# A per-group pooling map multiplied into the input projection's weights on the chip

**Profiler page.** How to read it: one execution, slowest core, us unless ns; L and a number is a source line. 1 busy time by engine, 2 the same in 40 slices (tenths; PEclk the granted TensorE clock), 3 DMA queues, 4 the chain that set the end, 5 groups by cost and what they waited for, 6 DMA issues and landing times.

```text
span 341.8 us, 8055 instructions; the slowest of 8 cores (335.2 to 341.8 us)
## 1 busy us (share of the span) xinstructions
PE 316.7 (93%) x2378; PEld 200.4 (59%) x2378; DVE 206.0 (60%) x448; ACT 210.3 (62%) x446; POOL 62.8 (18%) x129
## 2 busy tenths in 40 slices
PE   4997699979499999999999999999999999999990
PEld 2345356847355855776577556856677656865650
DVE  1327823798459588767875687355673566046635
ACT  2656884777425775577557757566657557675624
POOL 5535840126002121003000210020000000000002
PEclk9999999999879999999999999999999999999996
DMA  7996999799915945363345032410035002500113
GB/s 135 197 236 139 190 207 207 160 193 230 171 58 169 240 117 153 123 204 31 94 150 144 1 96 76 144 61 3 0 125 153 3 3 77 140 0 2 52 74 123
DMA packets 29227, 39.99 MB, mean 117 GB/s; under 512 B 19553, under 2 KB 20081, under 8 KB 29186
## 3 DMA queue, kind: packets, MB, share of 16 engines
q1 hardware_dynamic: 26594, 31.87, 34.6%
q0 software_dynamic: 2448, 7.08, 13.5%
q10 hardware_dynamic: 144, 0.52, 0.5%
HBM read 33.70 MB, written 8.39 MB: 123 GB/s over the span
## 4 chain that ended last, share of the span: by engine, by line
PE 79%; DMA 8%; issue 3%; ACT 3%; POOL 3%; DVE 2%; DVEq 0%; ACTq 0%; SPq 0%; POOLq 0%
PE bank L625 17%; PE bank L567 15%; PE bank L532 15%; PE bank L645 8%; PE bank L514 8%; PE bank L456 5%; DMA wo<-w_o 4%; DMA xt<-x 3%; PE bank L485 2%; PE bank L496 2%; PE bank L590 2%; DMA xt<-meta 1%; PE bank L507 1%; PE bank L542 1%; PE bank L464 1%
## 5 line engine op out<-in xcount | busy, mean ns | idle before, releaser
L763 ACT ACTIVATE pTb<-bank 128x512 bf16<-128x512 f32 x128 | 75.0, 598 | 31.9 <-PE bank L625 29.0
L625 PE MATMUL bank<-qr,keys 128*128 128x512 bf16 (+1 forms) x160 | 54.6, 357 | 0.0
L625 PE MATMUL bank<-qa,keys 128*128 128x512 bf16 (+1 forms) x160 | 54.5, 357 | 0.0
L645 PEld LDWEIGHTS bank<-Vaug,pTb 128*128 128x128 bf16 x512 | 38.6, 98 | 21.3 <-issue 0.2
L645 PE MATMUL bank<-Vaug,pTb 128*128 128x129 bf16 x512 | 48.2, 220 | 0.0
L1037 POOL TENSOR_SCALAR stat<-stat 128x1 f32<-128x1 f32 (+1 forms) x31 | 7.5, 242 | 210.5 <-DVE junk L1015 157.9
L977 DVE TENSOR_TENSOR y<-bank,y 128x512 f32<-128x512 f32 x28 | 19.3, 689 | 26.2 <-PE bank L567 26.2
L567 PE MATMUL bank<-wo,poT 128*128 128x512 bf16 x112 | 30.5, 396 | 4.3 <-DMA wo<-w_o 4.3
L823 DVE SCALAR_TENSOR_TENSOR xs<-xt,stat,gin 128x1024 bf16<-128x1024 f32 (+1 forms) x17 | 21.6, 1279 | 16.6 <-POOL stat L1040 16.5
L514 PE MATMUL bank<-wag,xnT 128*128 128x512 bf16 x128 | 30.2, 379 | 0.0
L532 PE MATMUL bank<-xnT,wpi 128*128 128x256 bf16 x256 | 29.9, 273 | 0.0
(11 more groups left out here) (121 smaller groups left out, 526.4 us busy)
## 6 DMA issues: line engine op xcount, KB each, us to landing
xt<-x SPq DMA_DIRECT2D x15, 512.0 KB, 7.4
y<-x SPq DMA_DIRECT2D x14, 512.0 KB, 4.3
out<-y SPq DMA_DIRECT2D x14, 512.0 KB, 2.8
rot<-rot_t SPq DMA_DIRECT2D x8, 384.0 KB, 6.0
wo<-w_o POOLq DMA_DIRECT2D x4, 512.0 KB, 14.1
wag<-w_ag POOLq DMA_DIRECT2D x2, 512.0 KB, 11.4
wpg<-w_pg POOLq DMA_DIRECT2D x2, 512.0 KB, 14.7
wpi<-w_pi POOLq DMA_DIRECT2D x2, 512.0 KB, 17.0
```

The costliest lines, as they stand in the source:

```text
L625: ins = e.matmul(s_bank(st)[:, cols], lhsT=keys[:, half, which], rhs=of(q), start=(half == 0 and k == 0), stop=(half == 1), skip_group_che ...
L645: ins = e.matmul(o_ap(p, hp, h, i, 0, 129), lhsT=pt[:, 256 * h + 128 * i:256 * h + 128 * i + 128], rhs=Vaug[:, m, 2 * hp + h, 0:129], star ...
L763: e.activation(out=pt[:, :], in_=s[:, 0:512], func=AF.Exp, scale=SCALE).then_inc(s_ex, 1)
```

**Timings so far.**

| | before |
|---|---|
| time, median of 3 runs | 342.22 us (341.86 to 343.98) |
| profiled execution: span | 341.8 us, the slowest of 8 cores (335.2 to 341.8) |
| TensorE matmuls busy | 316.7 us (93%) |
| VectorE busy | 206.0 us (60%) |
| ScalarE busy | 210.3 us (62%) |
| GpSimd busy | 62.8 us (18%) |
| chain that ended last | TensorE 79%, DMA 8%, issue 3%, ScalarE 3%, GpSimd 3%, VectorE 2% |
| mean granted TensorE clock of the slowest core | 0.982 |

**Reference program.**

```python
u = rmsnorm(h, norm_g) @ w_in
pool_in, pool_gate, c_q, c_kv, k_r, attn_gate = jnp.split(u, SPLIT_POINTS, axis=-1)
pool_out = jax.nn.silu(pool_gate) * pool_mixer(pool_in, pool_w, pool_scale)
...
def pool_mixer(u, pool_w, pool_scale):     # 4 groups of 128 channels, windows 2, 4, 8, 16
    for g, w in zip(groups, POOL_WINDOWS):
        c = jnp.cumsum(g, axis=1)
        c_prev = jnp.pad(c, ((0, 0), (w, 0), (0, 0)))[:, :L]
        mean = (c - c_prev) / jnp.minimum(count_max, float(w))
        outs.append(mean - g)
    pooled = jnp.stack(outs, axis=2).astype(u.dtype)
    mixed = jnp.einsum("blgc,gcd->blgd", pooled, pool_w)   # a 128x128 map per group
    return mixed.reshape(B, L, D_POOL) * pool_scale
...
mix = jnp.concatenate([pool_out, attn_out], axis=-1) @ w_out
return h + mix                               # then a final rmsnorm
```

**Modification.**

- The host hands over the pooling part of `w_in` transposed (`w_piT`) in place of `w_pi`, the same number of bytes. It lands in a place that `y` takes later.
- Eight new units `wf0` to `wf7`, in `EARLY` ahead of `pim` (the projection of the meta tokens): each makes 128 of the 1024 input rows of the mapped weights for all 4 groups, four matmuls of 128x128 into one bank; ScalarE copies the even ones and VectorE the odd ones into `wpi`. `pim` waits for all eight.
- The units `pm` on TensorE go. Sums and means run on mapped channels; the mean is written in f32 over the sums (in `ta`, `tb`), `pld` goes, and VectorE multiplies it from SBUF by scale and gate.
- At `load4` the map is loaded ahead of the transposed weights.

```diff
     qa10 v20 ctr6 pg01 qr11 sq8 wf0 wf1 wf2 wf3 wf4 wf5 wf6 wf7 pim qr20 sc000 qa20 pi00 pi01 xtr7 ...
...
+        def pooled(g):
+            return tb[:, g - 1, 16:272] if g % 2 else ta[:, g, 16:272]
# TensorE
+                elif kind == "wf":
+                    c = ev[1]
+                    if first("wpiT"):
+                        e.wait_ge(d_wp, 16)
+                        e.wait_ge(d_wpi, 32)
+                    for g in range(4):
+                        ins = e.matmul(bank[:, 128 * g:128 * g + 128], lhsT=wpiT[:, g, 128 * c:128 * c + 128],
+                                       rhs=wp[:, g, :], start=True, stop=True)
+                    ins.then_inc(filled[b], 1)
                 elif kind == "pim":
                     if first("wpi"):
-                        e.wait_ge(d_wpi, 32)
+                        for c in range(8):
+                            after(("wf", c))
...
-                elif kind == "pm":
-                    p, k = ev[1:]
-                    if first("wp"):
-                        e.wait_ge(d_wp, 16)
-                    e.wait_ge(s_pld, 4 * p + 2 * k + 2)
-                    for g in range(2):
-                        ins = e.matmul(bank[:, 256 * g:256 * g + 256], lhsT=wp[:, 2 * k + g, :],
-                                       rhs=pld[:, 2 * k + g, :], start=True, stop=True)
...
                     if first(("pool", p)):
-                        after(("pm", p, 0))
-                        after(("pm", p, 1))
+                        e.wait_ge(s_po, 4 * p + 4)
# ScalarE
+                elif kind == "wf" and ev[1] % 2 == 0:
+                    c = ev[1]
+                    e.wait_ge(filled[b], n)
+                    e.activation(out=wpi[:, c, :], in_=bank[:, 0:512], func=AF.Copy).then_inc(emptied[b], 1)
# VectorE
+                elif kind == "wf" and ev[1] % 2:
+                    c = ev[1]
+                    e.wait_ge(filled[b], n)
+                    e.tensor_copy(out=wpi[:, c, :], in_=bank[:, 0:512]).then_inc(emptied[b], 1)
...
-                        e.scalar_tensor_tensor(out=pld[:, g, :], in0=(tb[:, g - 1, 16:272] if g % 2 else ta[:, g, 16:272]),
+                        e.scalar_tensor_tensor(out=pooled(g), in0=pooled(g),
                                                scalar=1.0 / WIN[g], in1=pin[:, g, 16:272], op0=ALU.mult,
                                                op1=ALU.subtract).then_inc(s_pld, 1)
...
-                    e.wait_ge(filled[b], n)
-                    for g in range(2):
-                        ins = e.scalar_tensor_tensor(out=poT[p % 2][:, 2 * k + g, :], in0=bank[:, 256 * g:256 * g + 256],
-                                                     scalar=psc[:, 2 * k + g:2 * k + g + 1], in1=sgp[:, 2 * k + g, :],
-                                                     op0=ALU.mult, op1=ALU.mult)
-                    ins.then_inc(emptied[b], 1)
+                    e.wait_ge(s_pld, 4 * p + 2 * k + 2)
+                    for g in (2 * k, 2 * k + 1):
+                        e.scalar_tensor_tensor(out=poT[p % 2][:, g, :], in0=pooled(g), scalar=psc[:, g:g + 1],
+                                               in1=sgp[:, g, :], op0=ALU.mult, op1=ALU.mult).then_inc(s_po, 1)
# GpSimd
                     elif k == 4:
-                        weights(wpi, wpi_d, d_wpi, 2)
                         e.dma_start(out=wp[:], in_=poolw_d).then_inc(d_wp, 16)
+                        e.wait_ge(s_cn, 1)
+                        for k2 in range(3):
+                            b2, n2 = ring["gb", k2]
+                            e.wait_ge(emptied[b2], n2)
+                        for q in range(2):
+                            e.dma_start(out=wpiT[:, 2 * q:2 * q + 2, :],
+                                        in_=wpiT_d[:, 2 * q:2 * q + 2, :]).then_inc(d_wpi, 16)
```

More of the change, by code:

```diff
@@ L30, in attention_steps @@
     return [(p, hp, m) for hp in range(2) for m in range(2 * p + 2)]
-ON_PE = ("gb", "xtr", "lat", "ctr", "wa", "qa", "qr", "v", "ga", "pim", "pi", "pg", "pm", "ot", "op", "lot", "lop")
+ON_PE = ("gb", "xtr", "lat", "ctr", "wa", "qa", "qr", "v", "ga", "wf", "pim", "pi", "pg", "ot", "op", "lot", "lop")
 XT_DMA = 7
@@ L52 @@
     xtr6 qa01 sq7 lat5 cn3 lat6 ctr3 ga10 cn4 ctr4 ga01 v01 load6 v12 cn5 qa11 ga00 qa00 qr10 ctr5 cn6 pg00 ga11
-    qa10 v20 ctr6 pg01 qr11 sq8 pim qr20 sc000 qa20 pi00 pi01 xtr7 pv000 xtr8 sc001 xs7 sc010 xs8 sq9 sc011 win00
+    qa10 v20 ctr6 pg01 qr11 sq8 wf0 wf1 wf2 wf3 wf4 wf5 wf6 wf7 pim qr20 sc000 qa20 pi00 pi01 xtr7 pv000 xtr8 sc001 xs7 sc010 xs8 sq9 sc011 win00
     pv001 v10 win01 v21 win02 mean00 qr21 v11 lat7 win03 lat8 pi10 sc100 pv010 xs9 ao00 pi11 mean01 ctr7 pv011 cn7
@@ L124, in columns @@
     return {"xtr": 1024, "lat": 3584, "ctr": 512, "wa": 512, "qa": 1024, "qr": 1024, "v": 512, "ga": 4096, "pim": 1800,
-            "pi": 4096, "pg": 4096, "pm": 512, "ot": 1024, "op": 4096, "sc": 1024, "pv": 516}.get(e[0], 0)
+            "pi": 4096, "pg": 4096, "wf": 512, "ot": 1024, "op": 4096, "sc": 1024, "pv": 516}.get(e[0], 0)
 def in_order(entries):
@@ L205, in build_nc @@
     wag_d = din("w_ag", (128, 8, 512))
-    wpi_d = din("w_pi", (128, 8, 512))
+    wpiT_d = din("w_piT", (128, 4, D))
     wpg_d = din("w_pg", (128, 8, 512))
@@ L322, in build_nc @@
         tb = sb("tb", (128, 3, 272), F32)
-        pld = sb("pld", (128, 4, 256), BF16)
         poT = [sb("poT%d" % i, (128, 4, 256), BF16) for i in range(2)]
@@ L333, in build_nc @@
         junk = sb("junk", (128, D), BF16, at=tcs_at)
+        wpiT = sb("wpiT", (128, 4, D), BF16, at=y_at + 4096)
         wqT = sb("wqT", (128, 4, 256), BF16, at=y_at)
@@ L357, in build_nc @@
         s_qr, s_win, s_pld, s_halo = sem("s_qr"), sem("s_win"), sem("s_pld"), sem("s_halo")
+        s_po = sem("s_po")
         s_sc, s_ex, s_pv, s_rd, s_ao = sem("s_sc"), sem("s_ex"), sem("s_pv"), sem("s_rd"), sem("s_ao")
@@ L526, in pe @@
                     p, k = ev[1:]
-                    w, d = (wpi, d_wpi) if kind == "pi" else (wpg, d_wpg)
-                    if first("w" + kind):
-                        e.wait_ge(d, 32)
+                    w = wpi if kind == "pi" else wpg
+                    if kind == "pg" and first("wpg"):
+                        e.wait_ge(d_wpg, 32)
                     for g in range(2):
@@ L534, in pe @@
                                            rhs=xnT[p % 3][:, c, :], start=(c == 0), stop=(c == 7))
-                    ins.then_inc(filled[b], 1)
-                elif kind == "pm":
-                    p, k = ev[1:]
-                    if first("wp"):
-                        e.wait_ge(d_wp, 16)
-                    e.wait_ge(s_pld, 4 * p + 2 * k + 2)
-                    for g in range(2):
-                        ins = e.matmul(bank[:, 256 * g:256 * g + 256], lhsT=wp[:, 2 * k + g, :],
-                                       rhs=pld[:, 2 * k + g, :], start=True, stop=True)
                     ins.then_inc(filled[b], 1)
@@ L582, in pe @@
                     if first(("pool", NP - 1)):
-                        after(("pm", NP - 1, 0))
-                        after(("pm", NP - 1, 1))
+                        e.wait_ge(s_po, 4 * NP)
                         after(("lot", 0))
@@ L750, in act @@
                     if p:
-                        b2, n2 = ring["pm", p - 1, k]
-                        e.wait_ge(emptied[b2], n2)
+                        e.wait_ge(s_po, 4 * p - 2 + 2 * k)
                     e.activation(out=sgp[:, 2 * k:2 * k + 2, :], in_=bank[:, 0:512].rearrange("q (g t) -> q g t", g=2),
@@ L904, in dve @@
                         if p:
-                            e.wait_ge(s_pld, 4 * p)
+                            e.wait_ge(s_po, 4 * p)
                         ins = e.tensor_tensor(out=ta[:, :, 1:272], in0=pin[:, :, 1:272], in1=pin[:, :, 0:271], op=ALU.add)
@@ L919, in dve @@
                     e.wait_ge(s_win, 4 * p + (2, 4)[k])
-                    if p:
-                        b2, n2 = ring["pm", p - 1, 1]
-                        e.wait_ge(filled[b2], n2)
                     for g in (2 * k, 2 * k + 1):
-                        e.scalar_tensor_tensor(out=pld[:, g, :], in0=(tb[:, g - 1, 16:272] if g % 2 else ta[:, g, 16:272]),
+                        e.scalar_tensor_tensor(out=pooled(g), in0=pooled(g),
                                                scalar=1.0 / WIN[g], in1=pin[:, g, 16:272], op0=ALU.mult,
@@ L936, in dve @@
                         e.wait_ge(d_psc, 16)
-                    e.wait_ge(filled[b], n)
-                    for g in range(2):
-                        ins = e.scalar_tensor_tensor(out=poT[p % 2][:, 2 * k + g, :], in0=bank[:, 256 * g:256 * g + 256],
-                                                     scalar=psc[:, 2 * k + g:2 * k + g + 1], in1=sgp[:, 2 * k + g, :],
-                                                     op0=ALU.mult, op1=ALU.mult)
-                    ins.then_inc(emptied[b], 1)
+                    if p >= 2:
+                        b2, n2 = ring["op", p - 2, 1, 1]
```

(9 more changed lines are left out.)

**Estimate beforehand.** The prediction took handovers up to the issue of wo's last quarter as the bound where the new products act, and TensorE later. Its sum: 342.2 + 4.7 - 0.8 - 3.0 = 343.1 us, range 339.8 to 346.3 us.

**After the run.** The kernel now needs 0.79% more time.

The changed kernel took 346.56 us (343.2 to 347.84, 8 runs). The kernel before, run again beside it, took 344.14 us (341.74 to 345.38, 8 runs). The ratio is 1.0079, with a 95% interval of 1.0043 to 1.0114: slower by 0.8%, or 2.7 us. In a second comparison the same pair gave 1.0053 (1.0024 to 1.0082).

What follows compares the result with a forecast made beforehand.

Steps and rivals of the forecast that it cites:

- the saving: On TensorE, 32 map matmuls of 256 columns removed: 3.5 us, of which about 3.0 us saved after wo landed.
- the vector operations keep off the chain: On VectorE, the products replacing the map products read SBUF in place of PSUM and stay off the chain of waits.
- the mechanism of the loss: Before the meta projection, eight evictions, VectorE ending later: start near 65.8 us, 4.7 us late, moving wo's issue with it.
- The small matmuls: On TensorE ahead of the meta projection, 32 added matmuls of 128 columns, an estimated 1.75 us.
- its bad side: New TensorE idling near 63 us may drop the clock, for about 346 us; slower by over 1% given 18%.
- the 0.8 us back: Allowance from waits on ScalarE between 68 and 72 us and a less crowded transfer of wo: 0.8 us regained.
- its strongest way to a faster kernel: At wo, 4.3 us idling shrinks, clock stays full: up to 3.3 us more, about 339 us; faster by over 1%: 12%.

**Why the prediction was wrong.**

**The main cause of the outcome.** The change pays for removing 32 map products with a wait early in the kernel. The meta projection has to wait until VectorE and ScalarE have evicted eight banks of mapped weights, 2.7 us on the slowest core, and TensorE's clock falls behind that wait. With the build of the weights done in full but no projection waiting for it (they read other weights), the kernel took 340.5 us, 0.994 of the kernel before; as changed it is 1.005 to 1.008 of it. The wait with what hangs on it is thus worth 1.1 to 1.4% (3.8 to 4.7 us), an estimate across two comparisons, and more than the 0.9% (3.1 us) that the removed products bring. With neither build nor map the kernel took 339.7 us, 0.991 of the kernel before.

**Right: the saving.** The prediction took 3.0 us for the map products that ran after the weights of the output projection had landed, where it had TensorE as the limit. Leaving out build and map brought 3.1 us, with an interval of 2.1 to 4.0 us. It also said that the vector operations keep off the chain. No product with scale and gate stands on the chain of any core, and none got slower. The mean took 416 ns before and after, the product with scale and gate 476 ns from PSUM before and 479 ns from SBUF after. By the Trainium skill, "VectorE: DVE Perf Modes", section "The perf-mode tier table", an operation on two tensors (tensor_tensor) runs at the base rate both with f32 in SBUF and with PSUM operands. The form used here has a scalar besides the two tensors, and the trace agrees: 479 ns from SBUF beside 476 ns from PSUM.

**Right: the mechanism of the loss, and most of its size.** The prediction had VectorE as the later of the evicting engines, the meta projection (the first that needs the mapped weights) 4.7 us late, and the issue of the last output weights moving with it. On the slowest core VectorE's four copies ran from 64.7 to 67.2 us and ended the wait, and the projection was 5.2 us late in the median of the cores. The small matmuls took 1.78 us where 1.75 us were estimated. What it did not have: on three of the eight cores TensorE also waited 0.4 to 1.4 us for the transposed weights to land.

**Wrong: the clock behind the wait was priced at nothing.** This is the step that failed. The prediction saw that TensorE would idle for some 3 us, named a drop of the clock behind it as its bad side, at about 346 us, and put nothing for it into the sum. It was the common case: six of eight cores in the first profile and seven of eight in the second had a mean granted clock of 0.92 between 58 and 80 us, where the kernel before had 1.00 on every core. That is 0.08 x 22 = 1.8 us of lost work on such a core; on the slowest one the 32 matmuls of the pooling input took 4.86 us in place of 3.49 us. The cores of one execution show the same price: from the meta projection to the issue of the last output weights, 19.4 to 19.5 us pass on the six with the drop and 17.8 us on the two without. With ten matmuls of zeros in the wait the clock stayed at 1.00 on all cores, and the kernel ran 1.4 us faster than the changed one beside it (343.0 against 344.4 us); the median of that stretch fell from 19.0 to 17.8 us. The Trainium skill, "TensorE: Matmul & The Clock Gate", section "What's actually happening", lists two states of the clock, 1.2 GHz and 2.4 GHz, full rate being released by activity. By that rule, 0.92 is a short stretch at half rate, and the trace agrees: on the slowest core the granted clock was 0.50 from 70 to 72 us and 1.00 again from 74 us, and single matmuls of 256 columns took up to 417 ns there and 273 ns elsewhere.

**Wrong: the 0.8 us back.** The prediction counted on waits of ScalarE and a quicker transfer to absorb 0.8 us before the output projection. Half of it came where the clock stayed up: the stretch from the meta projection to the issue of the weights, 18.2 us before, took 17.8 us on such cores. On the others the drop took more than that, so that the median lateness grew from 5.2 us to 6.1 us. The transfer brought nothing: from the issue to the start of the output projection it was 10.3 us before and 10.2 us after, and 6.0 us of lateness were left there. What did come back came at another place: between 80 and 126 us four of eight cores had a clock of 0.93 to 0.96 before, and none was under 1.00 in the first profile after. TensorE waited less for the output weights there (2.4 us against 4.3 us on the slowest cores); that this kept the clock up was not tried by itself. A clock that stays full there is what the prediction had named as its strongest way to a faster kernel, and it too was not in the sum. It gave back an estimated 1.3 us per core in this profile (1 minus the clock is 0.0275 in the mean over the cores, times 46 us). It is not steady: in a later profile of the changed kernel three of eight cores had 0.96 there.

**The sum redone, as medians over cores of the profiled pair:** 6.0 us late at the output projection, less 3.0 for the map products, less 1.3 for the clock after 80 us (a mean), is 1.7 us; the cores' spans rose by 1.6 us. That execution was the fastest of its eight, and the ratio over all runs is 1.0079, or 1.0053 in the second comparison. Its predicted counterpart, 343.1 over 342.2, was 1.003. That it came this near is in part luck: a clock drop that the sum left out and a clock gain that it left out pull against each other. Of the 3.5 us between 343.1 and the measured 346.56 us, 1.9 us are the base: the kernel before stood at 344.1 us when it was run beside the changed one, over the 342.2 us of the three runs that the prediction rested on. From 342.2 us, the measured ratio gives 344.9 us, inside the predicted 339.8 to 346.3 us.

**What stays open.** How much of the loss the clock makes lies between 1.1 and 2.6 us by two comparisons whose intervals are wide. The rest of the wait, an estimated 2.1 to 2.8 us (the kernel with matmuls of zeros in the wait against the one in which no projection waits), goes with the late start of the projection. The trace also shows DMA less busy between 58 and 80 us (0.57 of the stretch against 0.82, medians over cores), but what that alone costs was not tried. Nor does any run show why two cores of the first profile and one of the second idled about as long as the others and kept the full clock.

**What to carry to other kernels.**

A product that is moved from the loop into a one-time build has to be priced where the build stands: here 1.78 us of small matmuls cost little, and the handover of eight banks to two other engines, in front of the first unit that needs the result, cost more than the whole saving. Where a change puts an idle stretch into a busy TensorE, look at the granted clock right behind it and count slowed matmuls as a term of the sum. Matmuls whose result nobody reads took the clock's part back here, about 1.4 us, and left the late start as it was; independent work that is useful was not tried in their place.

**What the runs showed of the hardware that was not expected.**

- Around the 32 matmuls of 128 columns that build the weights, TensorE waited 2.5 to 2.8 us in all in the first profile of the changed kernel and 2.5 to 3.5 us in the second, for the evictions alone or for the transposed weights and the evictions together. A lower clock followed on six and seven of eight cores. The two cores of the first profile that kept 1.00 had waited 2.8 us (in two waits of 1.4 us) and 2.7 us, no less than the others. The wait of 1.4 us for the copy into Vaug, at 79.8 us on the changed kernel's slowest core, was not followed by a lower clock (1.00 from 80 to 126 us).
- Matmuls of zeros kept the clock up: ten of 512 columns in 2.2 us, with 1.00 from 58 to 80 us on all eight cores in both profiles.
